# Products around the inner norms of a two-block network computed in two halves of the tokens

### What does this kernel compute?

```python
def rms_norm(x, g):
    xf = x.astype(jnp.float32)
    y = xf * lax.rsqrt(jnp.mean(xf * xf, axis=-1, keepdims=True) + EPS)
    return (y * g.astype(jnp.float32)).astype(x.dtype)
...
    for l in range(DEPTH):
...
        h = rms_norm(x, g_pre_mix[l]) * (1 + sc_mix) + sh_mix
        y = mixer(h, w_in[l], w_conv_m[l], b_conv_m[l], w_q[l], w_k[l], w_v[l], w_gates[l], b_gates[l],
                  g_mh[l], w_dw[l], b_dw[l], g_cn[l], b_cn[l], w_out[l])
        x = x + gt_mix * rms_norm(y, g_post_mix[l])

        h = rms_norm(x, g_pre_mlp[l]) * (1 + sc_mlp) + sh_mlp
        f = jnp.square(jax.nn.relu(h @ w_ff1[l].astype(h.dtype))) @ w_ff2[l].astype(h.dtype)
        x = x + gt_mlp * rms_norm(f, g_post_mlp[l])
    return x
```

### What was edited?

A function `seam` on each engine replaces the four inner passages from one product through two norms to the next product. The last blocks of the product before and the first two of the product after are computed in halves of 256 tokens, two half tiles sharing a bank of PSUM; the small products with ones, and the squares, residuals and modulations, are issued half by half between them. A block's two pieces are awaited one by one. The roots of a half stay in PSUM (`dst` is `None`). The second block after the seam is split into `w_lo` by VectorE in place of GpSimd. Tile 7's square goes straight to the product with ones, and three places (`square_place`) hold squares of `x`. In the plan of blocks two empty places are put ahead of the matrix-vector blocks that are mixed into the MLP.

```diff
+HALF = (slice(0, T // 2), slice(T // 2, T))
...
+        follow.extendleft([None] * 2)
...
+        split_by_vector = [(key, 0, 1) for key in (*(f"up0_{l}" for l in range(DEPTH)), "glu10", "q2")]
...
+            def finish_half(c, s):
+                bank = ("sum_square", c)
+                ps = banks.of[bank] if s else banks.take(bank, (res_prod, (c, DT - 1, 1)))
+                if s:
+                    pe.wait_ge(*res_prod.at(c, DT - 1, 0))
+                pe.wait_ge(*sq_added.at(c, "post", DT - 2, s))
+                pe.e.matmul(ps[:, HALF[s]], ones[:, :], ssum[:, HALF[s]], start=True, stop=False)
+                pe.wait_ge(*squared.at(c, "post", DT - 1, s))
+                pe.e.matmul(ps[:, HALF[s]], ones[:, :], sq_ring[1][:, HALF[s]], start=False, stop=True).then_inc(
+                    full.mark(*bank, s), 1)
+                if s:
+                    banks.release(bank)
+            def square_half(c, n, s):
+                bank = ("mean_square", c)
+                ps = banks.take(bank, (h_tmp, (c, DT - 1, 1))) if (n, s) == (1, 0) else banks.of[bank]
+                if s:
+                    pe.wait_ge(*h_tmp.at(c, DT - 1, 0))
+                for i in (n - 1, n):
+                    pe.wait_ge(*squared.at(c, i, s))
+                    m = pe.e.matmul(ps[:, HALF[s]], ones[:, :], square_place(i)[:, HALF[s]], start=i == 0, stop=i == DT - 1)
+                    m.then_inc(full.mark(*bank, s) if i == DT - 1 else sq_read.mark(c, i, s), 1)
+                if (n, s) == (DT - 1, 1):
+                    banks.release(bank)
+            def seam(c, last, c2, first, beside=None):
+                key, kt, rhs, bank, drained = last
+                n_kh = kt // 4
+                def half(ps, blk, m, k, operand, s, start, stop):
+                    hi, lo, ready = operand
+                    pe.wait_ge(*ready)
+                    return three(ps, slot_of[blk], 512 * k + P * m, hi[:, HALF[s]], lo[:, HALF[s]], start, stop)
+                def take_pairs(s):
+                    return [banks.take((*bank(n), s), drained(n + 1, s)) for n in (4, 6)]
+                pair = [take_pairs(0), take_pairs(1) if n_kh > 2 else None]
+                for kh in range(n_kh - 2):
+                    blk = (key, 1, kh)
+                    feed.drop(blk)
+                    block_ready(blk)
+                    for m in range(4):
+                        for s in range(2):
+                            for k in range(4):
+                                mm = half(pair[s][m // 2][:, HALF[m % 2]], blk, m, k, rhs(4 * kh + k), s,
+                                          kh == 0 and k == 0 and m % 2 == 0, False)
+                    read_by[blk] = block_read, blk
+                    mm.then_inc(block_read.mark(*blk), 1)
+                beside_b = {(0, 1): [(finish_half, c, 0)], (1, 0): [(square_half, c2, 1, 0)],
+                            (1, 1): [(square_half, c2, 3, 0)],
+                            (1, 2): [(square_half, c2, 5, 0), (square_half, c2, 7, 0)]}
+                for j in range(2):
+                    kh = n_kh - 2 + j
+                    blk = (key, 1, kh)
+                    feed.drop(blk)
+                    for two in range(2):
+                        block_ready(blk, [two])
+                        for m in range(4):
+                            for k in (2 * two, 2 * two + 1):
+                                mm = half(pair[0][m // 2][:, HALF[m % 2]], blk, m, k, rhs(4 * kh + k), 0,
+                                          kh == 0 and k == 0 and m % 2 == 0, j == 1 and k == 3)
+                            if j and two and m % 2:
+                                mm.then_inc(banks.close((*bank(4 + m - 1), 0)), 1)
+                if pair[1] is None:
+                    pair[1] = take_pairs(1)
+                for j in range(2):
+                    kh = n_kh - 2 + j
+                    blk = (key, 1, kh)
+                    for m in range(4):
+                        for do, *which in beside_b.get((j, m), ()):
+                            do(*which)
+                        for k in range(4):
+                            mm = half(pair[1][m // 2][:, HALF[m % 2]], blk, m, k, rhs(4 * kh + k), 1,
+                                      kh == 0 and k == 0 and m % 2 == 0, j == 1 and k == 3)
+                        if j and m % 2:
+                            mm.then_inc(banks.close((*bank(4 + m - 1), 1)), 1)
+                    if j == 0:
+                        read_by[blk] = block_read, blk
+                        mm.then_inc(block_read.mark(*blk), 1)
+                    else:
+                        read_by[blk] = full, (*bank(6), 1)
+                key, rhs, bank, drained = first
+                ps = [banks.take(bank(m), drained(m)) for m in range(4)]
+                beside_a = {(0, 2, 0): (finish_half, c, 1), (1, 1, 0): (square_half, c2, 1, 1),
+                            (1, 2, 0): (square_half, c2, 3, 1), (1, 3, 0): (square_half, c2, 5, 1),
+                            (1, 3, 2): (square_half, c2, 7, 1)}
+                for j in range(2):
+                    blk = (key, 0, j)
+                    feed.drop(blk)
+                    for k in range(4):
+                        block_ready(blk, [k // 2])
+                        for m in range(4):
+                            if (j, k, m) in beside_a:
+                                do, *which = beside_a[j, k, m]
+                                do(*which)
+                            half(ps[m][:, HALF[0]], blk, m, k, rhs(4 * j + k, 0), 0, j == 0 and k == 0,
+                                 j == 1 and k == 3)
+                blk = (key, 0, 0)
+                for k in range(4):
+                    for m in range(4):
+                        mm = half(ps[m][:, HALF[1]], blk, m, k, rhs(k, 1), 1, k == 0, False)
+                read_by[blk] = block_read, blk
+                mm.then_inc(block_read.mark(*blk), 1)
+                blk = (key, 0, 1)
+                for m in range(4):
+                    if m and beside:
+                        beside(m - 1)
+                    for k in range(4):
+                        mm = half(ps[m][:, HALF[1]], blk, m, k, rhs(4 + k, 1), 1, False, k == 3)
+                    mm.then_inc(banks.close(bank(m)), 1)
+                read_by[blk] = full, bank(3)
+                feed.ahead()
+                if beside:
+                    beside(3)
...
+            def square_x(c, c2, n, s):
+                act.wait_ge(*x_new.at(c, n, s))
+                if n > 2:
+                    act.wait_ge(*sq_read.at(c2, n - 3, s))
+                act.e.activation(square_place(n)[:, HALF[s]], x[n][:, HALF[s]], ACT.Square).then_inc(squared.mark(c2, n, s), 1)
+            def seam(c, last, n_kh, evac, c2, first, sh):
+                act.e.preload_act_table_set(LN_EXP)
+                for kh in range(n_kh):
+                    feed.drop((last, 1, kh))
+                for n in range(4, DT):
+                    evac(n, 0)
+                finish_rstd((c, "post", 0), ("sum_square", c), None, 0)
                 for n in range(DT):
-                    act.wait_ge(*h_tmp.at(c, n))
-                    act.e.activation(h_hi[n][:, :], mod_tmp[n % 4][:, :], ACT.Identity, bias=sh[:, n:n + 1]).then_inc(
-                        h_hi_ready.mark(c, n), 1)
+                    square_x(c, c2, n, 0)
+                    if n == 4:
+                        feed.have((first, 0, 0))
+                evac(4, 1)
+                evac(5, 1)
+                finish_rstd((c2, 0), ("mean_square", c2), None, 0)
+                for n in range(3):
+                    h_part(c2, n, sh, 0)
+                evac(6, 1)
+                evac(7, 1)
+                for n in range(3, DT):
+                    if n == 6:
+                        feed.have((first, 0, 1))
+                    h_part(c2, n, sh, 0)
+                finish_rstd((c, "post", 1), ("sum_square", c), None, 1)
+                for n in range(DT):
+                    square_x(c, c2, n, 1)
+                finish_rstd((c2, 1), ("mean_square", c2), None, 1)
+                for n in range(DT):
+                    h_part(c2, n, sh, 1)
+                for kh in range(2):
+                    feed.drop((first, 0, kh))
+                feed.ahead()
...
-            def modulate(c, s, sh):
+            def modulate(c, s, sh, half=None, beside=None, split=None):
+                cut, i = (slice(0, T), 1) if half is None else (HALF[half], half)
+                root = (rstd if half is None else banks.of["mean_square", c])[:, cut]
                 def lo_part(n):
-                    dve.wait_ge(*h_hi_ready.at(c, n))
-                    dve.e.scalar_tensor_tensor(h_lo[n][:, :], mod_tmp[n % 4][:, :], sh[:, n:n + 1],
-                                               h_hi[n][:, :].bitcast(F32), ALU.add, ALU.subtract).then_inc(
-                        h_ready.mark(c, n), 1)
+                    dve.wait_ge(*h_hi_ready.at(c, n, i))
```

(174 more changed lines are left out.)

195 lines of the change are left out of this document (106 added, 89 removed).

### Where does the old version spend its time?

One profiled execution on the slowest core, in us unless ns is written; L12 is line 12 of the kernel. 1 busy time (PEld: TensorE's weight loads), 2 busy tenths in 40 slices (PEclk: granted clock), 3 DMA queues, 4 the chain that ended last, 5 costly groups with the idle time before them and its releaser, 6 DMA issues.

```text
span 2646.5 us, 28684 instructions
## 1 busy us (share of the span) xinstructions
PE 2416.2 (91%) x11181; PEld 1848.8 (70%) x11181; DVE 1000.4 (38%) x1872; ACT 1009.6 (38%) x1651; POOL 1116.5 (42%) x616
## 2 busy tenths in 40 slices
PE   5999889799999989987989999996999898999997
PEld 2777647577777758764756777784788666888886
DVE  1678852231112169985213111214221582203322
ACT  2335564333323232556434332324222573322323
POOL 1347724333334534773443343353442322444443
PEclk7999989899999989998989999997999998999998
DMA  6544301244553323220133443332222111343331
GB/s 215 193 159 151 104 1 58 85 159 159 168 177 133 96 96 93 84 64 17 48 96 103 136 131 119 116 96 88 64 67 63 45 25 46 98 128 96 95 96 48
DMA packets 166678, 265.72 MB, mean 100 GB/s; under 512 B 28304, under 2 KB 52368, under 8 KB 166544
## 3 DMA queue, kind: packets, MB, share of 16 engines
q1 hardware_dynamic: 158192, 249.54, 29.6%
q10 hardware_dynamic: 8352, 14.35, 1.6%
HBM read 255.46 MB, written 8.39 MB: 100 GB/s over the span
## 4 chain that ended last, share of the span: by engine, by line
PE 77%; DVE 10%; ACT 7%; POOL 2%; issue 2%; DMA 1%; SPq 0%; DVEq 0%; ACTq 0%
PE bank L571 23%; PE bank L573 22%; PE bank L572 22%; DVE bank L1751 3%; DVE acc L1777 2%; PE bank L541 2%; DVE y L1656 1%; POOL w_lo L2122 1%; PE bank L860 1%; POOL conv_acc L2168 1%; DVE x_all L1650 1%; PE bank L846 1%; PE bank L553 1%; PE bank L836 1%; DMA w_raw<-in_w_ada 1%
## 5 line engine op out<-in xcount | busy, mean ns | idle before, releaser
L2122 POOL TENSOR_TENSOR w_lo<-w_raw,w_hi 128x1024 fp32r<-128x1024 f32 x344 | 815.4, 2392 | 1065.2 <-ACT w_hi L1043 1064.6
L571 PE MATMUL bank<-h_hi,w_lo 128*128 128x512 f32 x1728 | 697.7, 404 | 52.7 <-POOL w_lo L2122 24.4
L573 PE MATMUL bank<-h_hi,w_hi 128*128 128x512 f32 x1728 | 679.5, 393 | 0.0
L572 PE MATMUL bank<-h_lo,w_hi 128*128 128x512 f32 x1728 | 679.3, 393 | 0.0
L1043 ACT ACTIVATE w_hi<-w_raw 128x1024 fp32r<-128x1024 f32 x344 | 341.7, 1041 | 840.6 <-PE bank L573 811.3
L571 PEld LDWEIGHTS bank<-h_hi,w_lo 128*128 128x128 f32 x1728 | 328.0, 190 | 178.1 <-issue 101.4
L573 PEld LDWEIGHTS bank<-h_hi,w_hi 128*128 128x128 f32 x1728 | 328.1, 190 | 70.9
L572 PEld LDWEIGHTS bank<-h_lo,w_hi 128*128 128x128 f32 x1728 | 329.0, 190 | 66.4 <-issue 3.1
L1751 DVE SCALAR_TENSOR_TENSOR bank<-a_pad,params,bank 128x512 f32<-128x512 f32 x406 | 276.0, 754 | 1.9
L571 PE MATMUL bank<-f_hi,w_lo 128*128 128x512 f32 x512 | 203.9, 398 | 7.7 <-DVE columns L1596 7.7
L573 PE MATMUL bank<-f_hi,w_hi 128*128 128x512 f32 x512 | 201.1, 393 | 0.0
(11 more groups left out here) (287 smaller groups left out, 3223.7 us busy)
## 6 DMA issues: line engine op xcount, KB each, us to landing
w_raw<-in_w_ff SPq DMA_DIRECT2D x128, 512.0 KB, 4.3
w_raw<-in_w_in SPq DMA_DIRECT2D x112, 512.0 KB, 3.7
w_raw<-in_w_ada SPq DMA_DIRECT2D x96, 512.0 KB, 4.8
w_raw<-in_w_in SPq DMA_DIRECT2D x64, 256.0 KB, 3.1
w_raw<-in_w_out SPq DMA_DIRECT2D x32, 512.0 KB, 3.8
w_raw<-in_w_mod SPq DMA_DIRECT2D x24, 512.0 KB, 5.7
x_spill<-x_all ACTq DMA_DIRECT2D x3, 2048.0 KB, 10.3
x_old<-x_spill ACTq DMA_DIRECT2D x2, 2048.0 KB, 9.1
```

Source lines behind the costliest of these rows:

```text
L571: pe.e.matmul(ps, w_lo[t][:, c0:c0 + P], hi, start=first, stop=False, skip_group_check=True)
L572: pe.e.matmul(ps, w_hi[t][:, c0:c0 + P], lo, start=False, stop=False, skip_group_check=True)
L573: return pe.e.matmul(ps, w_hi[t][:, c0:c0 + P], hi, start=False, stop=last, skip_group_check=True)
L2122: pool.e.tensor_tensor(w_lo[t][:, place], raw[s][:, 0:size], w_hi[t][:, place].bitcast(F32), ALU.subtract).then_inc(raw_free[s], 1)
```

### What were the times without the change?

| | us |
|---|---|
| median of 3 runs | 2648.16 |
| lowest, highest | 2647.52, 2648.18 |
| the profiled execution | 2647.85 |
| its span | 2646.5 |

### Faster or slower?

Faster: a run takes 1.4% less time than it did.

| | us |
|---|---|
| before, median of 4 | 2647.84 (2645.26 to 2648.18) |
| after, median of 4 | 2610.15 (2608.96 to 2611.36) |
| ratio | 0.986, 95% interval 0.9843 to 0.9877 |
| profiled execution after, its span | 2611.36, 2610.0 |

37.7 us less. From the page of the kernel after: the head of part 1 and TensorE's line, with its clock in part 2.

The account below looks back on a forecast made before the run. The prediction took the chain behind a norm to bound the four inner seams, some 122 us lost. Each seam would lose 18 us instead of 30.5: 50 us gained, less 2 for later weight splits, 2648 - 48 = 2600 us, range 2580 to 2624.

Parts of the forecast that it names:

- Main cause: At the four inner seams, one half's norm chain beside the other half's products: each seam loses 18 us instead of 30.5.
- Price of halving: 960 products each issued as two of 256 columns, starting 0.11 to 0.12 us apart against 0.23: about 11 us added.
- First stretch: At each seam, the first half's chain of about 16 us beside 11.5 us of half products: 5 us lost.
- Second stretch: At each seam, the second half's chain starts 9 us in, then 6.4 + 4: 19 us against 11.5, 7.7 lost.
- Clock: At each seam, 2.5 us lost to TensorE's lower clock.
- The forecast's slower case: Half products at each seam run at double time: 184 us added against at most 122 regained, about 2700 us; slower 0.04.
- The sum: Over the four seams: 50 us gained, less 2 us, giving 2600 us.
- later weight splits: Weight splits coming later: 2 us taken off the 50 us gained.
- VectorE's part: At each seam, VectorE finishes first-half modulation, the moved split and two evacuations 9 us in, before the second half's chain starts.

### Why was the prediction right, and where its terms were off?

The forecast was 2600 us (2580 to 2624), the measured time 2610.15 against 2647.84 before.

- **Main cause, forecast and shown.** The kernel gains because each half's norm chain now runs beside the other half's products, where TensorE used to stand for 27 us with only small products. With TensorE's products merely ordered so that neither chain runs beside any of them, and all else as in the changed kernel, it took 2671.7 us, 0.9% more than before the change. The overlap is worth 54 us in the four seams (354.2 against 299.9 us), 30 of them from the first half's chain and 24 from the second's. Halving and rearranging cost about 22 of those: without any overlap the seams took 17.1 us more than before the change (354.2 against 337.1), although 4.5 us of matrix-vector work had moved out of them.
- **Price of halving, right.** Forecast 11 us for 960 products, from starts 0.11 to 0.12 us apart in place of 0.23 (0.12 and 0.227 would make 12.5). Halving them alone in the kernel before cost 8.8 us between the medians, 10 by the ratio of 1.0038.
- **First stretch, right.** Forecast: 5 us lost beside 11.5 of half products, while the first half's chain runs. Measured in the first seam: 17.2 us, 5.6 lost.
- **Second stretch, mis-sized.** Here the second half's chain runs beside the next product's first half. Forecast: 19 us, with VectorE free 9 us in, a residual of 6.4 and then 4 us to the first product. Measured 22.5: VectorE was done with the residual after 15 us, as forecast, but the next product came 7.5 us later and not 4. The term had the small products with ones ready on the spot; they stand in TensorE's order between half products, which it had first to catch up with. Twelve of these ran at a granted clock of 0.50 and took 2.9 us, where 0.12 us each make 1.4. With the small products behind all the first half's products the stretch took 18.8 us. 1.5 of the 3.7 us came back at once, as the clock was then at 0.72 over 6.2 us of products.
- **The last seam, left out.** It gained 4.5 us where the other seam behind an MLP gained 8.9. I had not followed the rotation matrix: TensorE now needs it within the seam, and GpSimd builds it behind the next block's 4.6 us of subtractions. Built ahead of the seam, it made the seam 5.9 us shorter (86.2 to 80.3).
- **Clock.** Forecast 2.5 us lost a seam. It stood at 0.92 over the 22.5 us of the second stretch, which is 1.8 us, and in the others at 1.00, against 0.61 in the old wait. Some 1.5 of these are the slow products just named, so that of the 3.5 us by which that stretch passed its 19 about 2 are not in the forecast's clock term either. The forecast's slower case, half products at the lower level throughout, did not come.
- **The sum, too high.** A seam behind the mixer gained 10.6 us (73.9 to 63.4), 1.1 of them matrix-vector work that only moved, where 12.5 was forecast. Its 192 whole products at 0.229 us are 44 us; beyond them it took 30.0 us before and 19.4 after, where the forecast had 30.5 and 18. All seams gave 32.7 us once 4.5 us of moved work is put back, and the forecast 50: the last seam is 8.0 us short of its 12.5, the other three 9.3 together. The 2 us that the forecast took off for later weight splits were not measured apart. Of the 37.7 us measured in all, 3.8 lie outside the seams, in stretches that vary by more than that between executions, and 1.2 between the profiled executions and the medians; I can't assign them. That the total came out within 10 us of the forecast is in this part luck.
- **VectorE's part.** The forecast counted its two subtractions of weights in the critical chain and so as a cost. With GpSimd doing them the kernel took 2620.5 us (ratio 0.9891 against 0.986) and the four seams 4.9 us more: left to VectorE they are the cheaper choice.

Not tried: the roots in PSUM and the two pieces awaited one by one were not undone singly. The kernels with and without overlap both have them, so their share in the 37.7 us is open.

### What carries over to other kernels?

Where a chain of small operations separates two large products, split the independent axis and lay one half's chain beside the other's products; price it as the halves' pitch against the wait. Then ask of each small product in the chain what stands ahead of it in TensorE's order, and of each operand whether its maker has been given other work first. A change of 5 us in 2600 is seen in the trace between two fixed products, not in a few timings.

### What did the runs show of the hardware?

- Products of 256 columns with a new weight tile each start 0.12 us apart although each weight load lasts 0.19: the loads overlap. Halving costs 3 to 4% (96 products in 21.97 us whole, in 22.72 and 22.82 as halves), where one load after the other would cost 67% (0.38 against 0.227 us).
- A VectorE operation with two tiles in SBUF took 2.60 us in place of 0.48 beside GpSimd's subtraction, and ended 0.3 us after it. The Trainium skill, SBUF — State Buffer, section "Who interferes with whom", says that a VectorE instruction with two SBUF inputs contends with a GpSimd one that reads SBUF, and calls the port pair that they share an exclusive lock; the run agrees (2601 ns against a median of 480, once in each of the four seams). In the kernel before, two residual products a seam took 1.75 us in place of 0.75 beside GpSimd's sums of squares.
- Where TensorE's idle time lies decides where its clock is lost, and here hardly how much. With the small products between others it was 0.50 over 2.9 us after a wait of 2.6 us, 1.8 us lost in the stretch; with all of them in one piece it was 0.72 over 6.2 us after 6.4 us with only 16 small products, 1.6 us lost. The first loss lengthened the chain within the second stretch, the second the run of products behind it, by 1.5 us.
